# First modulation in pairs of k tiles, two weight chunks tile by tile between them, and softmax, projection and recurrent parts redone

**Trace summary.** How to read it: one execution, slowest core, us unless ns; L and a number is a source line. 1 busy time by engine, 2 the same in 40 slices (tenths; PEclk the granted TensorE clock), 3 DMA queues, 4 the chain that set the end, 5 groups by cost and what they waited for, 6 DMA issues and landing times.

```text
span 1713.9 us, 27205 instructions
## 1 busy us (share of the span) xinstructions
PE 1590.9 (93%) x11284; PEld 1429.4 (83%) x11284; DVE 1068.9 (62%) x1546; ACT 735.5 (43%) x1044; POOL 103.9 (6%) x97
## 2 busy tenths in 40 slices
PE   4999899999999998979999989669999998899997
PEld 2787576787878787958999978659999988899997
DVE  4644745343343347576666676757877876887875
ACT  3213633223131333164444544326554657664553
POOL 1100000000000000000000020000110200020110
PEclk8999999999999998999999989869999998999999
DMA  9652154334242332224554434204555433454451
GB/s 398 252 221 74 72 198 148 123 119 151 98 148 106 138 147 99 101 89 172 180 193 174 171 113 148 99 1 152 187 181 194 173 129 142 158 187 178 183 184 46
DMA packets 35725, 258.35 MB, mean 151 GB/s; under 512 B 3984, under 2 KB 4000, under 8 KB 4528
## 3 DMA queue, kind: packets, MB, share of 16 engines
q1 hardware_dynamic: 29088, 211.12, 33.9%
q0 software_dynamic: 6544, 45.90, 7.0%
HBM read 255.95 MB, written 1.05 MB: 150 GB/s over the span
## 4 chain that ended last, share of the span: by engine, by line
PE 79%; DVE 14%; ACT 4%; issue 2%; DMA 2%; SPq 0%; DVEq 0%; ACTq 0%
PE ps L467 18%; PE ps L468 17%; PE ps L469 17%; PE ps L487 4%; PE ps L488 4%; PE ps L489 4%; PE ps L554 2%; DVE w_lo L1327 2%; PE ps L538 2%; PE ps L540 2%; PE ps L539 2%; DMA w_raw<-in_w_stream 2%; DVE small L1455 1%; PE ps L575 1%; ACT w_hi L930 1%
## 5 line engine op out<-in xcount | busy, mean ns | idle before, releaser
L930 ACT ACTIVATE w_hi<-w_raw 128x1024 fp32r<-128x1024 f32 x380 | 398.2, 1056 | 609.6 <-PE ps L469 376.4
L1327 DVE TENSOR_TENSOR w_lo<-w_raw,w_hi 128x1024 fp32r<-128x1024 f32 x378 | 466.0, 1237 | 242.1 <-ACT w_hi L930 239.3
L467 PE MATMUL ps<-h_hi,w_hi 128*128 128x256 f32 (+1 forms) x1712 | 542.0, 317 | 21.8 <-DVE h_lo L1576 6.8
L468 PE MATMUL ps<-h_lo,w_hi 128*128 128x256 f32 (+1 forms) x1712 | 534.8, 312 | 0.0
L469 PE MATMUL ps<-h_hi,w_lo 128*128 128x256 f32 (+1 forms) x1712 | 534.3, 312 | 0.0
L467 PEld LDWEIGHTS ps<-h_hi,w_hi 128*128 128x128 f32 x1712 | 331.5, 194 | 51.8 <-issue 16.3
L469 PEld LDWEIGHTS ps<-h_hi,w_lo 128*128 128x128 f32 x1712 | 331.5, 194 | 17.5
L468 PEld LDWEIGHTS ps<-h_lo,w_hi 128*128 128x128 f32 x1712 | 331.6, 194 | 16.5 <-issue 0.4
L487 PE MATMUL ps<-g_hi,w_hi 128*128 128x256 f32 (+1 forms) x448 | 140.4, 313 | 0.0
L488 PE MATMUL ps<-g_lo,w_hi 128*128 128x256 f32 (+1 forms) x448 | 140.4, 313 | 0.0
L489 PE MATMUL ps<-g_hi,w_lo 128*128 128x256 f32 (+1 forms) x448 | 140.4, 313 | 0.0
(11 more groups left out here) (302 smaller groups left out, 2129.3 us busy)
## 6 DMA issues: line engine op xcount, KB each, us to landing
w_raw<-in_w_stream SPq DMA_DIRECT2D x190, 1024.0 KB, 4.8
ada_r<-in_w_ada POOLq DMA_DIRECT2D x20, 1024.0 KB, 5.2
ada_g<-in_w_ada POOLq DMA_DIRECT2D x16, 1024.0 KB, 6.9
ada_r<-in_w_ada SPq DMA_DIRECT2D x4, 1024.0 KB, 14.2
ada_g<-in_w_ada SPq DMA_DIRECT2D x4, 1024.0 KB, 22.6
ada_s<-in_w_ada POOLq DMA_DIRECT2D x4, 1024.0 KB, 5.0
x<-in_x_in SPq DMA_DIRECT2D x2, 1024.0 KB, 7.4
pmat<-in_pool_mats POOLq DMA_DIRECT2D x2, 1024.0 KB, 9.9
```

What stands on the lines that cost most here:

```text
L467: mm(o, wh, hi[:, k, cols], start=(k == 0), stop=False)
L468: mm(o, wh, lo[:, k, cols], start=False, stop=False)
L930: A(w_hi[:, n % 2, k, :].rearrange("p k n -> p (k n)"), w_raw[:, n % 4, k.start * CH:k.stop * CH], ACT.Copy)\
L1327: TT(w_lo[:, n % 2, k, :].rearrange("p k n -> p (k n)"), w_raw[:, n % 4, k.start * CH:k.stop * CH], w_hi[:, n % 2, k, :].rearrange("p k n ...
```

**Timings so far.**

| what | value |
|---|---|
| time, median of 3 runs | 1713.98 us (1712.97 to 1714.82) |
| the profiled execution, its own time | 1715.81 us |
| span of the profile | 1713.9 us |
| TensorE matmul busy | 1590.9 us (93%) |
| VectorE busy | 1068.9 us (62%) |
| ScalarE busy | 735.5 us (43%) |
| GpSimd busy | 103.9 us (6%) |
| TensorE on the chain that ended last | 79% |
| VectorE on that chain | 14% |
| DMA | 258.35 MB, mean 151 GB/s |
| mean granted TensorE clock | 0.961 of full speed |

**Computes.**

```python
def ada_params(cvec, w_ada, b_ada):
    return jnp.split(jax.nn.silu(cvec) @ w_ada + b_ada, N_ADA, axis=-1)

def first_block(x, c, ctx, c_ctx, w_ada, b_ada, g_mix, g_mlp, w_in, ...):   # DEPTH = 2, 256 + 256 tokens, D_MODEL = 1024
    for l in range(DEPTH):
        sa, ca, ga, sm, cm, gm = ada_params(c_lat, w_ada[l], b_ada[l])
...
        h = modulate(rms_norm(x, g_mix[l]), sa, ca)         # h * (1 + scale) + shift
        hc = modulate(rms_norm(ctx, g_mix[l]), sa_c, ca_c)
        u, q, k, v = split_heads(h @ w_in[l])
        uc, qc, kc, vc = split_heads(hc @ w_in[l])
...
        o_att = diff_attn_blocks(q, k_all, v_all, lam)      # w = softmax_1 - lam * softmax_2, then w @ v
        mix = jnp.concatenate([pool_mixer(u, w_pool[l], s_pool[l]),
                               head_out(o_att, g_subln[l], lam_init)], axis=-1)   # rms_norm(o) per head
        x = x + ga * (mix @ w_out[l])
        x = x + gm * sq_relu_mlp(modulate(rms_norm(x, g_mlp[l]), sm, cm), w_mlp1[l], w_mlp2[l])
...
    return rms_norm(x, g_final)
# then: an even layer (block attention beside gated linear attention), its gated conv feed-forward,
# an odd layer (the recurrent one below), its feed-forward, and a last rms_norm

def odd_mixer(x, w_in, conv_w, conv_b, w_a, b_a, w_x, b_x, lam, w_out):
    gate_branch, xr = jnp.split(x @ w_in, 2, axis=-1)
    xr = causal_dwconv(xr, conv_w, conv_b)
...
    log_a = (-LRU_C * r.astype(jnp.float32)) * jax.nn.softplus(-lam.astype(jnp.float32))
```

**Modification.**

- At the start the input `x` is loaded first, and the weight chunks 0 and 1 behind the first two of the eight `w_ada` chunks. The eight are reordered so that two of them give shift and scale of two k tiles. TensorE goes through chunks 0 and 1 together, tile by tile, with the remaining three pairs of `w_ada` chunks between the tiles. GpSimd no longer forms `w_lo` of chunk 1. The input projection of the first layer goes round three pairs of PSUM banks, not two.
- Attention: the second softmax is scaled by minus lambda times the ratio of the sums and added to the unscaled first one; the first sum's reciprocal is put into the factors of the head norm. The first two chunks of the output projection go as a pair, halves of four k tiles first, with the transposes of the heads between tiles.
- Before the even layer GpSimd adds the squares (that VectorE added), and the last `w_hi` and `w_lo` halves of a layer stand behind the norm's work.
- Recurrent layer: its constants are formed in the first layer; VectorE multiplies them in ahead of one wide exponential and one wide tanh per half; VectorE also rounds the result to `xr_hi`; weight halves are formed earlier within a step.
- The result is stored in four parts.

```diff
-            sp.dma_start(vec[:, :], vec_in).then_inc(vec_in_s, 16)
             for half in range(2):
                 t = slice(4 * half, 4 * half + 4)
                 sp.dma_start(x[:, t, :], x_in[:, t, :]).then_inc(x_in_s[half], 16)
+            sp.dma_start(vec[:, :], vec_in).then_inc(vec_in_s, 16)
+            sp.dma_start(cst[:, :], cst_in).then_inc(cst_in_s, 16)
             for i in range(ADA_START):
                 sp.dma_start((ada_r + ada_g)[i][:, :], w_ada[i]).then_inc(ada_start_in[i], 16)
-            for r in range(4):
+                if i == 1:
+                    for r in range(2):
+                        sp.dma_start(w_raw[:, r, :], w_stream[r]).then_inc(raw_in[r], 16)
+            for r in range(2, 4):
...
+            for t in range(0, KT, 2):
+                sp.wait_ge(out_ready, t + 2)
+                sp.dma_start(out[:, t:t + 2, :], y_out[:, t:t + 2, :]).then_inc(stored, 16)
...
+            for j in (1, 2):
+                pool.wait_ge(sq_done, 16 + j + 1)
+                if j == 2:
+                    pool.wait_ge(sq_used, 13)
+                nc.gpsimd.tensor_tensor(acc2[:, :, :], acc2[:, :, :], sq[:, j % 2, :, :], ALU.add).then_inc(sq_used, 1)
+            pool.wait_ge(sq_used, 14)
+            nc.gpsimd.tensor_tensor(acc2[:, 0, :], acc2[:, 0, :], acc2[:, 1, :], ALU.add).then_inc(sq_used, 1)
...
+            def first_group(group):
+                first_ada(2 * group)
+                first_ada(2 * group + 1)
+                first_columns(group)
...
+            for k in range(KT):
+                pe.wait_ge(h_ready, k + 1)
+                for n in range(2):
+                    if k == 0:
+                        pe.wait_ge(half_lo, n + 1)
+                    if k == KT // 2:
+                        pe.wait_ge(lo_ready, n + 1)
+                    for m in range(2):
+                        o = ps[:, 2 * n + m, :]
+                        wh, wl = w_hi[:, n, k, m * P:(m + 1) * P], w_lo[:, n, k, m * P:(m + 1) * P]
+                        mm(o, wh, h_hi[:, k, :], start=(k == 0), stop=False)
+                        mm(o, wh, h_lo[:, k, :], start=False, stop=False)
+                        last = mm(o, wl, h_hi[:, k, :], start=False, stop=(k == KT - 1))
+                    if k == KT // 2 - 1:
+                        last.then_inc(half_used, 1)
+                    if k == KT - 1:
+                        last.then_inc(gemm_done, 1)
+                if k in (0, 1, 3):
+                    first_group((1, 2, None, 3)[k])
...
+                    bank, free = (2 * (n % 3), n - 2) if l == 0 else (None, None)
+                    if l == 0 and c < 2:
+                        pass
+                    elif c < 4:
                         width = ALLT if l == 0 or c >= 2 else SEQ
-                        gemm_f(n, h_hi, h_lo, slice(0, width), hr if c == 0 else None)
+                        gemm_f(n, h_hi, h_lo, slice(0, width), hr if c == 0 else None, bank=bank, free=free)
                     else:
-                        gemm_t(n, 4 if l == 0 or c < 6 else 2)
+                        gemm_t(n, 4 if l == 0 or c < 6 else 2, bank=bank, free=free)
...
+                if len(units) == 8:
+                    return {"middle": finish, "after": {(0, 3): output(0), (1, 0): output(1)}}
+
+                def two():
+                    outputs(q0)
+                    outputs(q0 + 1)
+                return {"middle": finish, "after": {(0, 3): two, (1, 1): output(2), (1, 2): output(3)}}
...
-                for c in range(4):
-                    n = N_WOUT[l] + c
-                    gemm_f(n, h_hi, h_lo, slice(0, ALLT if l == 0 else SEQ), None, middle=finish if c == 0 else None)
+                width = slice(0, ALLT if l == 0 else SEQ)
+                gemm_f_pair(N_WOUT[l], h_hi, h_lo, width, None, early=KT // 2, **finish)
+                for c in (2, 3):
+                    gemm_f(N_WOUT[l] + c, h_hi, h_lo, width, None)
...
+                        ends = l == 1 and it is None and c == 7
+                        if not ends:
+                            split((0,))
...
-                for t in range(4 * half, 4 * half + 4):
-                    A(rg_a[:, t, :], rg_r[:, t, :], ACT.Exp, scale=S2[:, 16 + t:17 + t])
-                    last = A(rg_t[:, t, :], rg_r[:, t, :], ACT.Tanh, scale=S2[:, 8 + t:9 + t])
-                last.then_inc(rg_exp, 1)
+                t = slice(4 * half, 4 * half + 4)
+                act.wait_ge(rg_log, half + 1)
+                A(rg_a[:, t, :], rg_r[:, t, :], ACT.Exp, scale=-1.0)
+                A(rg_t[:, t, :], rg_r[:, t, :], ACT.Tanh).then_inc(rg_exp, 1)
...
-                    own.step(nc.vector.reciprocal(small[:, S_R:S_R + 2], small[:, S_Z + 2 * (u % 2):S_Z + 2 * (u % 2) + 2]))
+                    z = S_Z + 2 * (u % 2)
+                    own.step(nc.vector.reciprocal(small[:, S_OSTD + i:S_OSTD + i + 17:16], small[:, z:z + 2]))
                     own.join()
-                    own.step(TT(sm(S_R + 1), sm(S_R + 1), sm(S_NLAM + l), ALU.mult))
+                    own.step(STT(sm(S_R), sm(S_ORS + i), sm(S_NLAM + l), sm(z), ALU.mult, ALU.mult))
                     if i >= 2:
                         dve.wait_ge(wgtT_done, u - 1)
-                    own.step(TS(wgt[:, u % 2, 0:w], prob[:, u % 2, 0, 0:w], sm(S_R), None, ALU.mult))
                     own.join()
-                    STT(wgt[:, u % 2, 0:w], prob[:, u % 2, 1, 0:w], sm(S_R + 1), wgt[:, u % 2, 0:w], ALU.mult, ALU.add)\
+                    STT(wgt[:, u % 2, 0:w], prob[:, u % 2, 1, 0:w], sm(S_R), prob[:, u % 2, 0, 0:w], ALU.mult, ALU.add)\
...
+            def first_raw(t):
+                dve.wait_ge(first_mod, t // 2 + 1)
                 if t >= 2:
                     dve.wait_ge(h_ready, t - 1)
                 for s in range(2):
                     c = slice(s * SEQ, (s + 1) * SEQ)
-                    last = TS(h_raw[:, t % 2, c], xn[:, t, c], mod[:, 0, 0, t, s:s + 1], ada[:, 0, t, s:s + 1], ALU.mult, ALU.add)
+                    last = STT(h_raw[:, t % 2, c], x[:, t, c], mod[:, 0, 0, t, s:s + 1], ps[:, 5, c], ALU.mult, ALU.mult)
                 last.then_inc(norm_raw, 1)
-                if t:
-                    first_lo(t - 1)
-                if t == 4:
+
+            def first_lo(t):
+                dve.wait_ge(norm_hi, t + 1)
+                for s in range(2):
+                    c = slice(s * SEQ, (s + 1) * SEQ)
+                    last = STT(h_lo[:, t, c], h_raw[:, t % 2, c], ada[:, 0, t, s:s + 1], h_hi[:, t, c].bitcast(F32), ALU.add,
+                               ALU.subtract)
+                last.then_inc(h_ready, 1)
+
+            first_columns(0)
+            dve.wait_ge(rbc_ready, 1)
+            first_raw(0)
+            split_lo(0, parts=(0,))
+            first_lo(0)
+            split_lo(1, parts=(0,))
+            first_raw(1)
+            first_lo(1)
+            for group in range(1, 4):
+                first_columns(group)
+                first_raw(2 * group)
+                if group == 1:
                     split_lo(0, parts=(1,))
-            first_lo(KT - 1)
-            dve.wait_ge(lo_ready, 2)
+                first_raw(2 * group + 1)
+                first_lo(2 * group)
+                first_lo(2 * group + 1)
+                if group == 1:
+                    split_lo(1, parts=(1,))
...
+            def y_split(i):
+                t = RG_TILES[i]
+                dve.wait_ge(rg_y, i + 1)
+                CP(xr_hi[:, t, :], rg_r[:, t, :]).then_inc(rg_yhi, 1)
                 dve.wait_ge(rg_yhi, i + 1)
-                t = RG_TILES[i]
                 TT(xr_lo[:, t, :], rg_r[:, t, :], xr_hi[:, t, :].bitcast(F32), ALU.subtract).then_inc(rg_ylo, t.stop - t.start)
...
+            for half in range(2):
+                t = slice(4 * half, 4 * half + 4)
+                dve.wait_ge(sig_r, 2 - half)
+                TT(rg_r[:, t, :], rg_r[:, t, :], bcl(S2[:, 8 + 4 * half:12 + 4 * half], SEQ), ALU.mult).then_inc(rg_log, 1)
```

More of the change, by code:

```diff
@@ L377, in _ @@
                     pool.dma_start(pmat[:, :, :, :], pool_mats).then_inc(pool_in, 16)
[L378 to L385, removed]
             pool.wait_ge(pv_done, 16)
@@ L446, in start_chunk @@
                 pe.wait_ge(half_lo, at(n + 1))
-                if n >= 2:
+                if n >= 2 and free != 0:
                     pe.wait_ge(psum_free, at(n - 1 if free is None else free))
@@ L491, in part @@
                             last.then_inc(half_used, 1)
+                        if after is not None and (c, k) in after:
+                            after[c, k]()
                     return last
@@ L494, in gemm_f_pair @@
                     start_chunk(n + c, at, free[c])
-                    part(n + c, range(early))
+                    part(n + c, range(early), c)
                 if middle is not None:
@@ L545, in gemm_t, with ada_chunk @@
                 last.then_inc(gemm_done, 1)
-            def ada_chunk(i, group, weights, landed, count):
-                if i == 0:
```

(133 more changed lines are left out.)

142 lines of the change are left out of this document (48 added, 94 removed).

**Forecast.** TensorE was taken to bound nearly the whole program, so only earlier starts or shorter waits count. Terms of 10.5, 6, 2.5, 2, 3.5 and 1.5 us summed to 26 us less, giving 1688 us, range 1675 to 1700 us.

**After the run.** Run time went down by 1.5%.

| | before | changed |
|---|---|---|
| time, median | 1713.58 us | 1686.88 us |
| lowest and highest | 1712.97 to 1714.82 | 1684.97 to 1689.5 |
| the profiled execution, its own time | 1715.81 us | 1689.5 us |
| span of the profile | 1713.9 us | 1687.7 us |

The ratio is 0.9851, with a 95% interval from 0.9836 to 0.9865: 26.7 us less by the medians. The time lies 1.1 us from the forecast of 1688.

The account below looks back on a forecast made before the run.

Parts of the forecast that it names:

- the start: First input projection: weights landing at 20 us, first h tile near 24, chunks 0 and 1 done near 58; 10.5 us gained.
- a part of 1.5: Split store at the end and earlier-formed recurrent layer constants, together about 1.5 us gained.
- That it needs the load order: Program start: chunks 0 and 1 behind only two w_ada chunks, chunk 0 landing at an estimated 20 us, not 34.5.
- Output projections: First halves of two chunks ahead of the head norm: 6 us back in the first layer, 2.5 in the second.
- One VectorE pass less per attention unit: Attention: it takes away 2 us of TensorE's 3.7 us of waits.
- Recurrent layer: Wider exponentials and VectorE's own rounding take away 3.5 us of the 6.9 us of waits.
- The store in four parts: End of the program: the split store, counted with the earlier constants, gives about 1.5 us.
- GpSimd's adds: Danger in the slower case: with copies moved to VectorE they eat the other gains; no size of their own.
- The way to the other side: Start: TensorE waits for w_ada at half clock, chunks end near 76, other gains eaten; 1719 us; slower: chance 0.03.

**Why the prediction was right, and where its terms were off.**

The forecast was 1688 us, from a sum of 26 us; measured were 1686.88 us against 1713.58, ratio 0.9851. The total came out close because one term was too large and others too small, and in that it was luck: the start gave 5.8 us by the first trace and not 10.5, while the recurrent layer and its constants gave 7.4 and not 3.5 with a part of 1.5. The main cause of the gain is the pairing of the first two output projection chunks: with it taken out the changed kernel took 1700.1 us, 0.9940 of the time before, against 0.9839 to 0.9851 with it, so it is worth 15 to 17 us by the ratios. The traces give less, 8.2 to 11.6 us in the two projections and 10.1 to 11.7 us in the span; by either it is the largest part. The rest is mainly the first steps of the recurrent layer and the new start of the program.

- **The start, forecast 10.5 us: the term that failed.** I had weight chunk 0 landed at 20 us, the first tile of `h` ready at 24, and chunks 0 and 1 done near 58 us, after 22.2 us of matmuls, 5.6 us of shift and scale chunks and 6 us for the half clock. The chunks were done at 60.9. The weights had landed by 18.3, but the first tile was ready at 25.8 only: the norm of `x` came last, and TensorE's wait of 3.5 us for `h_lo` ends there. From then on 35.1 us passed, 32.0 of work and 3.1 of waits; I had 33.8 of work and no wait. The half clock cost 2.3 us and not 6, as only about the first 12 matmuls had it (5.1 us, where 12 at 0.23 us take 2.8). The waits are for rows of shift and scale; the longest, 2.0 us, has two weight halves of 1.14 us ahead of it on VectorE. The waits of TensorE in that stretch; start us, us, line, operation, [idle before it and what ended it]:

```profile
25.82 0.76 PE L742 MATMUL ps<-h_hi,w_hi 128*128 128x512 f32 x1 [3.48 <-DVE h_lo L1654]
...
33.37 0.61 PE L712 MATMUL ps<-cst,rows 128*128 128x4 f32 x4 [0.55 <-DVE rows L1630]
...
40.65 0.61 PE L712 MATMUL ps<-cst,rows 128*128 128x4 f32 x4 [1.98 <-DVE rows L1630]
...
49.28 0.61 PE L712 MATMUL ps<-cst,rows 128*128 128x4 f32 x4 [0.55 <-DVE rows L1630]
```

  In the kernel before, chunk 1 ended at 70.4, with one pair of shift and scale chunks (1.86 us) more behind it. That leaves 70.4 less 60.9 less 1.86, or 7.6 us, at equal work. By the first pooling copy, where attention begins, it is 5.8 us (2.7 us in the second trace of the changed kernel). One part of the loss is that the last columns of shift and scale are now added after the last chunk and attention waits for them: TensorE waits 3.2 us there, not 2.2, and its clock falls to 0.66 just behind (1.00 in the same place before). With the old start put back into the changed kernel, the time was 1689.3 us against 1682.6 (by the ratios 5.0 us, uncertain by some 4).
- **That it needs the load order** was right: with the two weight chunks loaded last again the time was 1696.1 us, and the first matmul waited until 36.5 us.
- **The start does not add by itself.** Put alone into the kernel before it gave a ratio of 1.0005 (0.9992 to 1.0017). In its trace the pooling comes 2.8 us earlier and attention takes 1.2 us longer, with a low clock for 10 us around the end of attention (0.50 and 0.54) where the kernel before has it for 5 (0.96, then 0.50). Ten runs spread from 1705.8 to 1714.6; seven of them have a mean granted clock of 0.957, the shortest 0.967, the kernel before 0.958 to 0.965. So the saving goes together with a lower clock; why the clock is lower, and why the removal costs 5 us, is not settled.
- **Output projections, forecast 6 and 2.5 us.** Right in mechanism: the waits of 2.3 us for the head norm and 1.6 us for `h_lo` are gone, and the clock between 210 and 220 us is 1.00. But of the idle time that I counted there, 2.7 and 3.6 us, the 2.7 us were the end of attention and stayed (2.8 us between 190 and 200 us); the waits inside the projection were 3.9 us. By the traces the pair brought 6.4 to 9.7 and 2.0 us (64.5 to 58.1 or 54.8; 35.8 to 33.8); in the first projection that is 2.5 to 5.8 us beyond the waits, and the granted clock is what differs there. The timed runs give 15 to 17 us by their ratios; the difference from the traces is not explained. The Trainium skill, "TensorE: Matmul & The Clock Gate", says under "HAM oscillation — how this bites in real kernels" that matmuls behind a wait run slower because the clock has been throttled in it, on top of the wait itself; the granted clock of 0.63 and 0.69 with the pair removed agrees.
- **One VectorE pass less per attention unit, forecast 2 us.** TensorE's waits for the softmax weights, `wgt`, went from 3.7 to 1.4 us, and the attention stretches fell by 0.9 to 2.2 us in the first layer and, counted from the last pooling copy to the last `o_n`, by 1.9 us in the second (not separated by a run).
- **Recurrent layer, forecast 3.5 us: right sign, but the step failed.** I took it from the 6.9 us wait before the output projection, by wider exponentials and VectorE's own rounding. That wait stayed, at 7.5 us, and the stretch from the first sigmoid to the last `xr_lo`, in which they stand, became 2.3 us longer. The gain came earlier. Moving the constants away brought 4.9 us up to the first `od_s`, the first output of the layer's projection (shown: with them back, the time was 1690.3 us, and in the trace 3.0 us more from the norm behind the second attention to the last `xr_lo`). I had put that into 1.5 us together with the store. Another 5.3 us came up to the first sigmoid, where the second weight half is formed behind `od_s` and not behind three convolution steps: it ends 1.8 us after `od_s` begins, instead of 5.7. This part was read from the traces alone.
- **The store in four parts** brought 1.5 us: from the last `y_out` to the end 3.2 us, not 4.7. Of the whole last stretch only 0.5 us is left, as the last norm took 0.7 us longer, with a granted clock of 0.50 between 1680 and 1685 us (0.65 between 1705 and 1710 before). No run isolates the store.
- **GpSimd's adds**, in the forecast only as a danger, cost about 0.8 us (46.8 us from the last `relu` of the second feed-forward to the even layer's first rotated `aq`, 46.0 before; 46.3 to 46.9 in the five other traces with them, 45.4 in the one without); no run isolates them.
- **The way to the other side**, TensorE at the half clock for all 96 matmuls of chunks 0 and 1 and both done near 76 us, did not come about: the clock was 0.50 between 25 and 30 us and full from about 31. Its price, 1719 us with the other gains eaten, was also low by its own terms: 76 less 70.4, and 1.86 us of work not yet done, are 7.5 us, or 1721 us.

The chain behind the last `od_s` shows the part of the recurrent layer where the second weight half moved. Before; start us, us, what:

```profile
1421.47 0.69 DVE od_s L1947
...
1425.14 0.88 DVE xr L1953 x2
1426.01 1.15 DVE w_lo L1327
1427.16 0.04 issue
1427.20 0.58 PE ps L894
```

After:

```profile
1398.57 0.68 DVE od_s L2042
1399.25 1.14 DVE w_lo L1391
1400.44 0.39 PE ps L952
```

**What to carry to other kernels.**

When one engine works in order and bounds the program, give it independent work in front of a dependent chain: half a chunk more ahead of the head norm brought more than any other part. Look for runs of tiny dependent operations where a stage begins, since some twenty of 0.2 us made one stage 4.9 us longer although the engine is busy for 62% of the span. And price a start by the chain that releases the first tile and each one behind it, not by loads and sums of work. Do not count on single changes to add up: the start brought nothing alone (ratio 1.0005) and some 5 us in the changed kernel. The three removals together, pair, constants and start, cost 30 us by their ratios where the whole change gave 27.5 on the same scale; that difference is within the noise of the ratios.

**What the hardware showed that was not expected.**

- Executions of one program differed by 5 us in 1685 (1682.4 to 1687.9), and the granted clock explains that in part at most: the three shorter and the two longer ones have the same mean clock, 0.966 to 0.967. In the other set of four it goes with the time (1689.5 us at 0.962, 1685.0 at 0.969). TensorE's records show the levels 1.2 and 2.4 GHz (0.50 and 1.00 granted), and a dip lay between 40 and 45 us in one trace (0.74) and behind 250 us (0.73) in another of the same kernel. "TensorE: Matmul & The Clock Gate" of the Trainium skill, "What's actually happening", says that the number of slow matmuls varies from run to run of one kernel; these traces agree.
- In the kernel before, VectorE's modulation took up to 2.44 us instead of 0.41 while GpSimd formed a weight half. The timeline of the kernel before; start us, us, engine, line, operation:

```profile
40.48 2.64 POOL L382 TENSOR_TENSOR w_lo<-w_raw,w_hi 128x1024 fp32r<-128x1024 f32 x1 [4.11 <-ACT w_hi L930]
...
40.93 2.66 DVE L1583 TENSOR_SCALAR h_raw<-xn,mod,ada 128x256 f32<-128x256 f32 x2
...
46.62 2.76 DVE L1583 TENSOR_SCALAR h_raw<-xn,mod,ada 128x256 f32<-128x256 f32 x2
...
46.84 2.39 POOL L382 TENSOR_TENSOR w_lo<-w_raw,w_hi 128x1024 fp32r<-128x1024 f32 x1 [3.72 <-DVE w_lo L1327]
```

  VectorE's two instructions ended 0.5 us behind GpSimd's the first time and 0.2 us the second. The Trainium skill, "SBUF — State Buffer", "Who interferes with whom", says that a two-port VectorE operation and a GpSimd operation take turns on a shared pair of ports; the rows agree. With GpSimd out of that stretch, the changed kernel's modulation never took more than 0.48 us; it is another instruction there, so this alone is no proof.
